# A modulation product turned into rows, its load moved ahead of the down slab's, and a throw-away product before one slab

### Which function is being tuned?

```python
def swiglu_ffn(x, w_in, w_out):
    gate, up = jnp.split(x @ w_in, 2, axis=-1)        # w_in: 1024 x 5632
    return (jax.nn.silu(gate) * up) @ w_out           # w_out: 2816 x 1024
...
h = h + 0.5 * swiglu_ffn(rmsnorm(h, ffn1_norm), ffn1_w_in, ffn1_w_out)
...                                                   # the first block's mixer
h = h + 0.5 * swiglu_ffn(rmsnorm(h, ffn2_norm), ffn2_w_in, ffn2_w_out)
...
c_act = jax.nn.silu(c)                                # 1024 values
mod = c_act @ w_ada + b_ada                           # w_ada: 1024 x 6144
shift1, scale1, gate1, shift2, scale2, gate2 = jnp.split(mod, 6, axis=-1)
```

### What was edited?

For the 20 early steps:

- The scaling by `c_act` moves from POOL to ACT (eight ACTIVATEs of 128x256, between silu and the cast of the up slab), but for the first step of each feed-forward, which POOL still scales.
- POOL folds into a buffer of its own (`ada_fold`), so that the load of the next step is released after the first addition; ACT rounds the folded 128x256 to fp32r (the high part), POOL subtracts to get the rest.
- The load of the next step is issued ahead of the down slab's load.
- PE sums over partitions with one fp32r product: the weights are `step_pick`, 128 x 20, with ones in column `step` alone (ACT copies it in each step out of a line of zeros with a one in it), the moving operand is the high and the low part side by side, 512 columns. It adds into 20 rows of bank 7, which long zeros clear once at the start of the first feed-forward. Long zeros at the end of a pass, and the wait ahead of them, go.
- In the middle of the last down slab of the second feed-forward, the 20 rows, copied to SBUF by DVE, are turned back into 40 columns by four fp32 products, and DVE waits for that before it adds the bias.
- Before slab two of the second feed-forward one product of 20 by 512 columns is put, into the bank that slab two overwrites.
- A small clear of `qkvp` is moved behind the first feed-forward's modulation on POOL, since the parts use its memory.

The four late steps keep the old form (`modulate_late`, `modulation_late`).

```diff
             # SP
-            def modulation(step):
-
-                if not isinstance(step, int) or step:
+            def modulation(step, late=False):
+
+                if late:
                     sp.wait_ge(*at("ada_free", step))
+                elif not isinstance(step, int) or step:
+                    sp.wait_ge(*at("ada_part", step * 5 - 3))
                 sp.dma_start(ada_raw[:, :, :], rows["w_ada_2"][:, :, bass.ds(step * 256, 256)]).then_inc(S("ada_loaded"), 16)
...
                     wide(s + 1 + i * 3, s + 1, w_in, i * 256 + (D_FF + 256 * start))
+                    modulation(i + (1 if name == "ffn1" else FF_STEPS))
                     deep(s + 2 + i * 3, s + 2, w_out, i + (start - 1))
-                    modulation(i + (1 if name == "ffn1" else FF_STEPS))
...
             # POOL
+            def modulation(step, name, scale=True):
+
+                flat = ada_raw[:, :, :].rearrange("p k m -> p (k m)")
+                fold, parts = ada_fold[name], ada_parts[name]
+                if scale:
+                    pool.wait_ge(*at("ada_loaded", step * 16 + 16))
+                    pool.tensor_tensor(ada_raw[:, :, :], ada_raw[:, :, :], c_act[:, :].unsqueeze(2).to_broadcast([P, KT, 256]),
+                                       ALU.mult).then_inc(S("ada_part"), 1)
+                else:
+                    pool.wait_ge(*at("ada_free", step))
+                pool.wait_ge(*at("ada_part", step * 5 + 1))
+                pool.tensor_tensor(fold[:, :], flat[:, 0:1024], flat[:, 1024:2048], ALU.add).then_inc(S("ada_part"), 1)
+                pool.wait_ge(*at("ada_part", step * 5 + 2))
+                pool.tensor_tensor(fold[:, 0:512], fold[:, 0:512], fold[:, 512:1024], ALU.add).then_inc(S("ada_part"), 1)
+                pool.wait_ge(*at("ada_part", step * 5 + 3))
+                pool.tensor_tensor(fold[:, 0:256], fold[:, 0:256], fold[:, 256:512], ALU.add).then_inc(S("ada_part"), 1)
+                pool.wait_ge(*at("ada_part", step * 5 + 5))
+                pool.tensor_tensor(parts[:, 1, :], fold[:, 0:256], parts[:, 0, :].bitcast(F32), ALU.subtract)\
+                    .then_inc(S("ada_free"), 1)
...
             # ACT
+                def high_sum(step):
+                    if not isinstance(step, int) or step:
+                        act.wait_ge(*at("ada_taken", step))
+                    act.wait_ge(*at("ada_part", step * 5 + 4))
+                    act.activation(step_pick[:, :], step_line[:, bass.ds(step * -1 + (ADA_EARLY - 1), ADA_EARLY)], ACT.Copy)
+                    act.activation(ada_parts[name][:, 0, :], ada_fold[name][:, 0:256], ACT.Copy).then_inc(S("ada_part"), 1)
+
+                def scale_rows(step):
+                    act.wait_ge(*at("ada_loaded", step * 16 + 16))
+                    for k in range(KT):
+                        ins = act.activation(ada_raw[:, k, :], ada_raw[:, k, :], ACT.Copy, scale=c_act[:, k:k + 1])
+                    ins.then_inc(S("ada_part"), 1)
...
                     cast_in_loop(s + 3, i, 3, 1)
                     silu(i + 2)
+                    high_sum(i + first)
+                    scale_rows(i + (first + 1))
                     cast_in_loop(s + 4, i, 3, 1)
                     act.wait_ge(taken, i * 3 + (s + 3))
                     round_hidden(i + 2)
                     cast_in_loop(s + 5, i, 3, 1)
...
             # DVE, end of the second feed-forward
                 dve.wait_ge(*at("ada_taken", ADA_EARLY))
+                dve.tensor_copy(ada_rows, ps[7][0:ADA_EARLY, :]).then_inc(S("ada_rows"), 1)
...
+                dve.wait_ge(*at("ada_cols", 1))
...
             # PE
+            def few_rows(bank, x):
+
+                pe.matmul(bank[0:ADA_EARLY, :], x[:, 0, 0:ADA_EARLY], x[:, 0:2, :].rearrange("p a t -> p (a t)"),
+                          start=True, stop=True, skip_group_check=True)
...
+            def modulate(step, name):
+
+                pe.wait_ge(*at("ada_free", step + 1))
+                pe.matmul(ps[7][0:ADA_EARLY, :], step_pick[:, :], ada_parts[name].rearrange("p a t -> p (a t)"), start=False, stop=False, skip_group_check=True)\
+                    .then_inc(S("ada_taken"), 1)
...
+            def turn_rows():
+
+                pe.wait_ge(*at("ada_rows", 1))
+                for half in range(2):
+                    for part in range(2):
+                        mm = pe.matmul(ps[7][:, half * ADA_EARLY:(half + 1) * ADA_EARLY],
+                                       ada_rows[:, part * T + half * P:part * T + (half + 1) * P], ident[0:ADA_EARLY, 0:ADA_EARLY],
+                                       start=(half == 0 and part == 0), stop=(part == 1), skip_group_check=True)
+                mm.then_inc(S("ada_cols"), 1)
...
                     pe.wait_ge(*at("x_in", 4))
+                    long_zeros(ps[7])
                     wide(s0 + 1, up_bank, high, low)
...
                 if name == "ffn2":
+                    few_rows(up_bank, high)
                     wide(s0 + 1, up_bank, high, low)
...
                     deep(i * 3 + (s + 2), slab=s + 2, begin=begin)
-                    modulate(i + (0 if name == "ffn1" else FF_STEPS - 1))
-                    pe.wait_ge(*at(name + "_gate", i + 2))
-                    long_zeros(gate_bank)
+                    modulate(i + (0 if name == "ffn1" else FF_STEPS - 1), name)
...
                     if m in (1, 3, 5):
                         mm.then_inc(S(name + "_bank"), 1)
+                    if name == "ffn2" and m == 3:
+                        turn_rows()
```

More of the change, by code:

```diff
@@ L304, in two_blocks @@
         raw = sb("raw", [P, SLOTS, SLAB])
+        step_line = sb("step_line", [P, 2 * ADA_EARLY])
+        step_pick = sb("step_pick", [P, ADA_EARLY], F32R)
         wh = sb("wh", [P, SLOTS, SLAB], F32R)
@@ L447, in two_blocks @@
         y_eps, z_eps, scale_m = kr, kr_raw, ps[6][:, T:2 * T]
+        ada_fold = {"ffn1": at_mat, "ffn2": w_v[:, 0:1024]}
+        ada_parts = {"ffn1": yl[:, 0:2, :], "ffn2": xh[:, 4:6, :]}
+        ada_rows = w_kn[0:ADA_EARLY, 0:512]
         gate_row, z_rows, z_junk = w_qn[:, 0:D], w_kn, w_v
@@ L663, in _ @@
                     deep(s + 1 + i * 6, s + 1, "w_mlp_out_2", i * 3 + r)
-                modulation(i + ADA_EARLY)
+                modulation(i + ADA_EARLY, late=True)
             for k in range(ADA_MLP * SLOTS + 1, MLP_STEPS):
@@ L684, in _, with modulation_late @@
             pool.memset(zero[:, :], 0.0).then_inc(S("zero"), 1)
-            pool.memset(qkvp[:, :, 0:3], 0.0).then_inc(S("pads"), 1)
+            ps_(pool.memset(step_line[:, :], 0.0))
+            ps_.sync()
+            pool.memset(step_line[:, ADA_EARLY - 1:ADA_EARLY], 1.0).then_inc(S("pads"), 1)
             pool.memset(mpad[:, :, 0:2], 0.0).then_inc(S("pads"), 1)
-            def modulation(step):
+            def modulation(step, name, scale=True):
[16 more added lines that the diff above has]
+                    .then_inc(S("ada_free"), 1)
+            def modulation_late(step):
                 flat = ada_raw[:, :, :].rearrange("p k m -> p (k m)")
@@ L716, in _ @@
             pool.wait_ge(low_done, 3)
-            modulation(0)
+            modulation(0, "ffn1")
             pool.dma_start(con[:, N_CONST_FIRST:N_CONST], a["table"][:, N_CONST_FIRST:]).then_inc(S("con_rest"), 16)
@@ L722, in _ @@
             with pool.Fori(0, FF_STEPS - 2) as i:
-                modulation(i + 1)
+                modulation(i + 1, "ffn1", scale=False)
+            pool.wait_ge(*at("ada_taken", FF_STEPS - 1))
+            pool.memset(qkvp[:, :, 0:3], 0.0).then_inc(S("pads"), 1)
             def add_pairs(n, ready, src, pairs=range(4)):
@@ L783, in _ @@
             pool.memset(upad[:, :, 0:PAD], 0.0).then_inc(S("upads"), 1)
-            with pool.Fori(0, FF_STEPS - 1) as i:
-                modulation(i + (FF_STEPS - 1))
+            modulation(FF_STEPS - 1, "ffn2")
+            with pool.Fori(0, FF_STEPS - 2) as i:
+                modulation(i + FF_STEPS, "ffn2", scale=False)
+            pool.wait_ge(*at("ada_free", ADA_EARLY))
             pool.wait_ge(*at("pos_loaded", 16))
@@ L840, in _ @@
             with pool.Fori(0, ADA_MLP) as i:
-                modulation(i + ADA_EARLY)
+                modulation_late(i + ADA_EARLY)
         @block.scalar
@@ L895, in round_hidden @@
                     act.activation(high[:, :, :], pair(hid[:, 3, :]), ACT.Copy).then_inc(S(name + "_fh"), 1)
+                def high_sum(step):
[9 more added lines that the diff above has]
+                    ins.then_inc(S("ada_part"), 1)
+                first = 0 if name == "ffn1" else FF_STEPS - 1
                 cast(s0 + 3)
@@ L900, in ffn, with one_pass @@
                 round_hidden(1)
-                with act.Fori(0, FF_STEPS - 2) as i:
+                def one_pass(i):
                     s = s0 + 2
@@ L909, in ffn @@
                     cast_in_loop(s + 5, i, 3, 1)
+                with act.Fori(0, FF_STEPS - 2) as i:
+                    one_pass(i)
                 s = s0 + 3 * FF_STEPS - 4
```

(5 more changed lines are left out.)

20 lines of the change are left out of this document (11 added, 9 removed).

### What did one profiled run look like?

How to read it: one execution, slowest core, us unless ns; L and a number is a source line. 1 busy time by engine, 2 the same in 40 slices (tenths; PEclk the granted TensorE clock), 3 DMA queues, 4 the chain that set the end, 5 groups by cost and what they waited for, 6 DMA issues and landing times.

```text
span 1002.4 us, 18812 instructions
## 1 busy us (share of the span) xinstructions
PE 975.8 (97%) x7645; PEld 926.8 (92%) x7645; DVE 779.9 (78%) x810; ACT 501.8 (50%) x587; POOL 511.0 (51%) x302
## 2 busy tenths in 40 slices
PE   9999999999989999999999999999989989999997
PEld 8999999998979899999999999978979979999996
DVE  5776565799995679887787779998978887768764
ACT  7433433477541474434334756667657454343432
POOL 4575767610054037577577699999940104314400
PEclk9999999999998999999999999999989999999999
DMA  8966858747360277686776475572236517675641
GB/s 270 360 211 227 275 194 276 242 129 211 96 198 8 84 224 244 232 270 209 261 241 213 140 194 159 142 216 85 85 109 204 193 50 245 228 247 195 216 161 43
DMA packets 166494, 190.06 MB, mean 190 GB/s; under 512 B 10654, under 2 KB 155628, under 8 KB 166316
## 3 DMA queue, kind: packets, MB, share of 16 engines
q1 hardware_dynamic: 165580, 186.13, 57.1%
q0 software_dynamic: 688, 3.07, 1.1%
q10 hardware_dynamic: 176, 0.15, 0.1%
HBM read 187.17 MB, written 2.16 MB: 189 GB/s over the span
## 4 chain that ended last, share of the span: by engine, by line
PE 73%; DVE 15%; POOL 4%; issue 3%; ACT 2%; SPq 1%; DMA 1%; ACTq 0%; DVEq 0%; POOLq 0%
PE ps L2079 46%; PE ps L2123 11%; PE ps L2131 9%; DVE wl L1348 5%; DVE ps L1756 2%; POOL work L825 2%; POOL con L822 2%; PE ps L2364 1%; PE ps L2310 1%; ACT wh L856 1%; PE ps L2175 1%; SPq L564 1%; POOL work L818 1%; PE ps L2151 1%; PE ps L2235 1%
## 5 line engine op out<-in xcount | busy, mean ns | idle before, releaser
L2079 PE MATMUL ps<-xh,wh 128*128 128x256 f32 x1208 | 340.1, 282 | 6.4 <-DVE work L1375 3.2
L2079 PE MATMUL ps<-xl,wh 128*128 128x256 f32 x1208 | 335.4, 278 | 0.0
L2079 PE MATMUL ps<-xh,wl 128*128 128x256 f32 x1208 | 335.2, 278 | 0.0
L1353 DVE TENSOR_TENSOR wl<-raw,wh 128x2048 fp32r<-128x2048 f32 x78 | 231.5, 2968 | 67.4 <-ACT wh L862 67.1
L2079 PEld LDWEIGHTS ps<-xh,wh 128*128 128x128 f32 x1208 | 228.1, 189 | 12.3 <-issue 7.1
L2079 PEld LDWEIGHTS ps<-xl,wh 128*128 128x128 f32 x1208 | 227.8, 189 | 0.5
L2079 PEld LDWEIGHTS ps<-xh,wl 128*128 128x128 f32 x1208 | 227.5, 188 | 0.0
L862 ACT ACTIVATE wh<-raw 128x2048 fp32r<-128x2048 f32 x78 | 149.9, 1922 | 138.3 <-PE ps L2079 101.4
L1348 DVE TENSOR_TENSOR wl<-raw,wh 128x2048 fp32r<-128x2048 f32 (+1 forms) x72 | 181.5, 2527 | 32.7 <-ACT wh L856 32.0
L692 POOL TENSOR_TENSOR ada_raw<-ada_raw,c_act 128x2048 f32<-128x2048 f32 x24 | 90.6, 3775 | 206.5 <-DMA ada_raw<-in_w_ada 201.3
L856 ACT ACTIVATE wh<-raw 128x2048 fp32r<-128x2048 f32 (+1 forms) x74 | 139.5, 1889 | 59.4 <-PE ps L2079 42.3
(11 more groups left out here) (426 smaller groups left out, 1773.0 us busy)
## 6 DMA issues: line engine op xcount, KB each, us to landing
raw<-in_ffn_w_in SPq DMA_DIRECT2D x43, 1024.0 KB, 7.6
ada_raw<-in_w_ada SPq DMA_DIRECT2D x24, 1024.0 KB, 5.1
raw<-in_ffn_w_out SPq DMA_DIRECT2D x22, 1024.0 KB, 6.5
raw<-in_w_in SPq DMA_DIRECT2D x18, 1024.0 KB, 5.3
raw<-in_w_mlp_in SPq DMA_DIRECT2D x16, 1024.0 KB, 5.5
raw<-in_w_mlp_out SPq DMA_DIRECT2D x16, 1024.0 KB, 4.9
raw<-in_w_mix_in SPq DMA_DIRECT2D x14, 1024.0 KB, 5.4
raw<-in_w_mix_out SPq DMA_DIRECT2D x4, 1024.0 KB, 5.2
```

The source lines that it names most:

```text
L1353: dve.tensor_tensor(wl[:, s % SLOTS, :], raw[:, s % SLOTS, :], wh[:, s % SLOTS, :].bitcast(F32), ALU.subtract).then_inc(low_done, 1)
L2079: mm = pe.matmul(bank[:, m * T:(m + 1) * T], w[:, k, m * P:(m + 1) * P], r[:, k, :], start=(m == 0 and k == 0 and j == 0), stop=(k == KT - ...
```

### What were the times without the change?

| what | us |
|---|---|
| median of 3 runs | 1004.22 (1003.13 to 1005.21) |
| the profiled execution | 1004.26 |
| its span, first to last instruction | 1002.4 |
| PE busy | 975.8 |
| DVE busy | 779.9 |
| POOL busy | 511.0 |
| ACT busy | 501.8 |
| ten passes of the first feed-forward | 173.98 |
| ten passes of the second feed-forward | 172.35 |

### Faster or slower?

Run time went down by 1.2%.

The changed kernel takes **992.36 us** (991.04 to 994.81, 4 runs) against 1004.72 (1003.13 to 1005.65, 4 runs): ratio 0.9881, 95% interval 0.986 to 0.9902. The forecast was 998.3, with 991.0 to 1006.5 as its range: 5.95 us forecast, 12.4 measured. The profiled execution took 991.05 us, its span is 989.2, so 13.2 us less than the span of before.

A forecast was written before the change was run, and what follows sets the result against it. TensorE, busy 97% of the span, bounds the kernel. Savings of 5.0 us in the first feed-forward and 3.35 in the second, less 0.4 and 2.0 once-only, give 5.95: from 1004.26 to 998.3 us, range 991 to 1006.5.

The forecast's parts named there:

- TensorE's seam: Between two passes of either feed-forward: modulation's products and long zeros; forecast to fall 0.34 us in the second, pass to 16.85.
- the ring of the modulation: Load, POOL, sum, product, next load: 17.42 us, holding TensorE in the first feed-forward; forecast to open to about 11 us.
- the tail: End of the second feed-forward: turning rows into columns and later DVE residual updates cost 2.0 us, bounds 0.8 and 2.8.
- the lower of the two bounds: 20-column product in the seam: 0.23 us if it streams like an MLP product, against 0.52 if it drains both sides.
- The rival "saves more than I count": Product streams in 0.23, next weight load hides under it: pass 16.65, 11.3 us gained, 993; chance 0.15.
- First feed-forward: Ten passes from 173.98 to 169.0 us, saving 5.0, by the cheaper seam and the opened ring.
- Second: Second feed-forward's ten passes from 172.35 to 169.0 us, saving 3.35, by the cheaper seam.
- The product ahead of slab two: The 20-by-512 product before the second feed-forward's slab two, with no wait to swallow it: costs 0.3 to 0.5, taken 0.4.
- The long zeros ahead of the first pass: Clear of bank 7 before the first feed-forward's second slab: no cost under the vectors' loads, 0.32 us without that cover.
- The loop through ACT and DVE: Casts, subtractions, modulation and rounding in each pass: 15.0 us bare, 16.8 with exclusions; as the bound with a loss, chance 0.16.
- exclusions: DVE and POOL excluding each other in the loop: 0.5 us before the subtraction, 1.3 before the hidden product.
- The ring's load: Modulation load in the new ring, 5.1 us median, 10.9 at worst; a few tenths expected in single passes, mean 16.9.

The follow-up runs named there:

- both experiments that ate it: Changed kernel with each load's scaling back on POOL: 997.28 us, ratio 0.9901; changed kernel with two more 256-column ACT copies a pass: 997.94 us, ratio 0.9903.
- the changed kernel's second profile: The changed kernel run again unchanged for a second profile and more times: 995.47 us, ratio 0.9897.

### Why was the forecast right, and where it was off?

**Right:** the direction, the range, that TensorE's seam sets the gain, that the ring of the modulation opens, and the tail (forecast 2.0; 2.09 and 2.66), where DVE's first residual starts 2.96 us later against the slab's start, with 2.8 forecast. The size of the gain was not right: it is about twice the forecast (12.4 us in the first measurements; in the second 9.8, against the 1005.27 of all runs of the kernel before that were made with it).

**The step that failed is the price of the seam.** What it saves was put at 0.66 - 0.32 = 0.34 us; the runs show 0.62. Two terms were mis-sized. The 20-column product was priced by the long zeros, 0.32; it takes 0.23, the streaming price of the earlier trace rows, the lower of the two bounds. And the gap *behind* the zeros, 0.21 us, stood in the wide pair's 11.10, where I had read 16.54 us of "matrix work" without asking why 96 products cost more than twice 48; I took it to lie in the zeros' 0.32. The rival "saves more than I count" held both, with the gap at 0.1, and its 993 is near what came, though some 3.9 us of the first profile's 13.2 are chance. The rule that a change of tiling mode drains TensorE ("TensorEngine Tiling (Array Packing)" in the Trainium skill, section Key Properties) was weighed against this product. The trace shows no drain for 128x20 weights (0.23 us, next load 0.12 behind). No row tells whether these, or the 128-by-8 weights in front of the idle 0.43 us of the earlier trace rows, change the mode at all; the latter are fp32 as well as narrow.

**First feed-forward:** forecast 5.0, measured 6.7 and 8.7. The ring opened: behind the early passes the first feed-forward runs at 16.57 like the second. The rest is the seam and the passes at the slow pace that the kernel before has there. **Second:** forecast 3.35, measured 6.2 and 5.8: ten passes at 0.62, and 0.4 from the quick pace of the first one, less what the early passes lost (166.18 is 0.5 more than ten times 16.57, in one stall; 166.54 is 0.8 more, at the slow pace).

**The product ahead of slab two** was booked as a loss of 0.4; it gains 0.6 on the slabs behind it, by a pace that I had not looked for, and loses that again in the changed kernel's early passes. The trace of the kernel before has the slow pace in the first pass of the second feed-forward, with a down slab of 5.65 at 387.98 against 5.44 in the later ones.

**The long zeros ahead of the first pass** were taken at nothing. The first pass starts 0.74 and 0.55 us later than before in the two pairs of profiles; what of it is theirs no run separates.

**The loop through ACT and DVE** was put at 15.0 bare and 16.8 with exclusions. It turns at 16.3. The exclusions exist and cost 1.6 in place of 1.8: the subtraction behind the scaling takes 2.79 where the one before it takes 2.28, the hidden product 1.78 where it takes 0.69 alone. Timeline of DVE:

```profile
111.49 2.79 DVE L1405 TENSOR_TENSOR wl<-raw,wh 128x2048 fp32r<-128x2048 f32 x1 [3.50 <-ACT wh L894]
114.20 1.78 DVE L1470 TENSOR_TENSOR hid<-hid 128x512 f32<-128x512 f32 x1
```

The margin to TensorE is 0.3 us. "Thin" was the right word: both experiments that ate it have a loop longer than TensorE's pass, 16.78 and 16.69, though in ten passes this costs TensorE little, and their times are not clear of the changed kernel's.

**The ring's load** was taken at 5.1 us; it lands after 7.5 in the median, and late loads held the early passes in the first profile: 18.0 us for one of them in the first feed-forward, 17.09 in the second, as the forecast allowed.

**Not foreseen, and not the change's:** in the 3.65 us between the feed-forwards in the first pair of profiles, 2.85 are a stretch of half clock and 1.04 the pace of 240 products. Both appear in the long form in the changed kernel's second profile.

**Open:** what switches the pace. At the start of the second feed-forward a 512-column product sets the quick one and its absence leaves the slow one, in both kernels. Elsewhere neither holds: the changed kernel's second profile runs its first two passes slow, the run with the zeros back ran the whole first feed-forward slow, five passes of the kernel before did so with their zeros, and without zeros seven ran quick.

### What carries over to other kernels?

Price a seam by the difference between the whole pass and the undisturbed pace of its products, not by the rows that stand in the seam: the gap behind a foreign product is booked to its successor. When work is moved to an engine in a loop, compute that loop's own period beside TensorE's; here 0.3 us lay between them. And an order of loads is part of the dependences: the same load one place later on the queue cost over 100 us.

### What did the runs show of the hardware?

- Products of 128x256 have two steady paces at full clock, 117.7 and 113.4 ns. At the start of the second feed-forward a single 512-column product ahead of 192 of them was worth 0.85 us for its 0.23; what switches the pace in general is open.
- A product of 512 moving columns costs 0.23 us in the seam with 20 or with 128 columns of weights.
- With POOL's scaling put back beside it, DVE's 128x2048 subtraction goes from 2.46 to 3.52 us in the mean.
- After TensorE's idle 3 us between 276 and 290 us, executions of the same kernel differ in how the clock falls: once, or twice with some 3 us more on the chain.
